# Who splits the weights in a hybrid layer's second group of projections

## The edit

GpSimd no longer makes the low halves of units 4 to 24 of this group (23 and 24 are the first two of the merge stage). VectorE makes them, at fixed places in its own program. The scaling of items 4 and 5 is parted from their low halves, and these now stand behind `hidden_out(0)`, the copy that TensorE's transpose needs. ScalarE writes the high half of a key item to both halves of the partitions, which VectorE did with a copy of its own.

```diff
@@ -2612,8 +2612,6 @@
                                                          in1=merge_bank(f), op0=ALU.add, op1=ALU.mult), (L, f))
             for f in range(len(MERGE)):
                 if MERGE_FIRST[f] // MERGE_STEP == k - 1 and (f == 0 or MERGE[f - 1][2] != MERGE[f][2]):
-                    if f == 0:
-                        dve.wait_ge(lo_ready, own[L, "uf"] + LEAD)
                     split_lo(dve, own[L, "uf"] + MERGE[f][2] + LEAD, early=True)
 
         def nsa_extra(L):
@@ -2746,8 +2744,11 @@
         def item_hi_act(act, L, n):
             act.wait_ge(scaled.sem, scaled.at((L, "rot", n)))
             for rows, side in SIDES:
-                dst = (nq_first, nq_second)[side][rows, n] if n < 4 else keys_hi[rows, side, n - 4]
-                op = act.activation(dst, item_scaled(n)[rows], ACT.Copy)
+                if n < 4:
+                    op = act.activation((nq_first, nq_second)[side][rows, n], item_scaled(n)[rows], ACT.Copy)
+                    continue
+                for half in (rows, OTHER[side]):
+                    op = act.activation(keys_hi[half, side, n - 4], item_scaled(n)[rows], ACT.Copy)
             part_hi.give(op, (L, "rot", n))
 
         def item_lo_dve(dve, order, L, n):
@@ -2761,7 +2762,6 @@
                         order.link(op)
                     continue
                 high = keys_hi[rows, side, n - 4].bitcast(F32)
-                order.link(dve.tensor_copy(keys_hi[OTHER[side], side, n - 4], high))
                 order.link(dve.tensor_tensor(keys_lo[rows, side, n - 4], src, high, ALU.subtract))
                 op = dve.tensor_tensor(keys_lo[OTHER[side], side, n - 4], src, high, ALU.subtract)
             h_ready.give(op, (L, "rot", n))
@@ -3193,15 +3193,23 @@
                             scaled.give(op, (L, "f", kv))
                         else:
                             order.link(op)
+
+            def low(p):
+                split_lo(dve, u + p, early=True)
+            dve.wait_ge(lo_ready, u + RING)
             for kv in range(2):
+                low(4 + kv)
                 split_value_dve(dve, (L, "f", kv), f_sum[kv][:], (f_hi, f1_hi)[kv][:], (f_lo, f1_lo)[kv][:])
             for n in range(ITEMS):
                 item_cosine_dve(dve, l, n)
                 if n:
                     item_sine_dve(dve, order, L, n - 1)
+                low(6 + n)
             item_sine_dve(dve, order, L, ITEMS - 1)
             order.sync()
+            low(12)
             inverses_dve(dve, L)
+            low(13)
             for t in range(4):
                 dve.wait_ge(evac_hi.sem, evac_hi.at(g + G_N + t))
                 order.link(dve.tensor_tensor(
@@ -3209,6 +3217,7 @@
                     bank(g + G_N + t)[:, 0:256].rearrange("p (a b n) -> p a b n", a=2, b=2),
                     nv_hi[:, t, :, 0:3:2, :].bitcast(F32), ALU.subtract))
                 evac.give(dve.tensor_copy(gt[:, t], bank(g + G_N + t)[:, 256:NAT2]), ("g", g + G_N + t))
+            low(14)
 
             def gate_hidden(n):
                 dve.wait_ge(prod.sem, prod.at(("g", g + G_Z[n])))
@@ -3236,18 +3245,29 @@
                 else:
                     scaled.give(op, (L, "gates"))
             gate_hidden(0)
+            low(15)
             scale_pair(2)
-            scale_pair(4)
+            low(16)
+            for n in (4, 5):
+                item_scale_dve(dve, order, L, n)
+            low(17)
             gate_hidden(1)
+            low(18)
             dve.wait_ge(h_ready.sem, h_ready.at((L, "rot", 3)))
             order.sync()
             hidden_out(0)
+            item_lo_dve(dve, order, L, 4)
             hidden_turned(0)
+            item_lo_dve(dve, order, L, 5)
+            for p in range(19, 23):
+                low(p)
             gate_hidden(2)
             dve.wait_ge(prod.sem, prod.at(("g", g + G_W[0])))
             evac.give(dve.tensor_copy(kcf[:, 0:NCMP], bank(g + G_W[0])[:, 0:NCMP]), ("g", g + G_W[0]))
+            low(23)
             hidden_out(1)
             hidden_turned(1)
+            low(24)
             key_norm_dve(dve, l)
             gate_hidden(3)
             key_rotate_dve(dve, order, L)
@@ -3343,9 +3363,8 @@
             ffn_pool(pool, "ffn3")
             first = own["by_gpsimd_2"]
             for l in range(2):
-                merge_units = own[("hy", l), "uf"] + LEAD
-                lows_gpsimd(pool, first, merge_units)
-                first = merge_units + MERGE_UNITS
+                lows_gpsimd(pool, first, own[("hy", l), "ub"] + RING)
+                first = own[("hy", l), "uf"] + LEAD + MERGE_UNITS
             lows_gpsimd(pool, first, own["units"])
 
         @block.tensor
```

## The program it belongs to

```python
proj = h @ w_in          # sb_q sb_k sb_v sb_z | n_q n_kc n_vc n_ks n_vs n_kw n_vw n_gate n_z ...
q = rope(rms_norm(split_heads(n_q, 8), q_norm_g), pos)
k_slc = rope(rms_norm(split_heads(n_ks, 2), k_norm_g[1]), pos)
k_win = rope(rms_norm(split_heads(n_kw, 2), k_norm_g[2]), pos)
# compressed keys and values: silu(blocks(n_kc or n_vc) @ cmp_w1 + b1) @ cmp_w2
# then attention over compressed, selected and windowed keys with q
```

## Where the time went without the edit

| | before |
|---|---|
| median of 3 runs | 3021.73 us (3021.05 to 3022.2) |
| profiled execution | 3025.34 us, span 3023.5 us, clock 0.984 |
| PE busy | 2882.8 us (95%) |
| DVE busy | 2134.4 us (71%) |
| ACT busy | 1415.1 us (47%) |
| POOL busy | 407.7 us (13%) |
| high half on ScalarE, one unit | 1.05 us |
| low half on VectorE, one unit | 1.22 us |
| low half on GpSimd, one unit | 2.47 us |
| 2041 to 2110 us (layer 0): PE, DVE, POOL busy | 69.00, 53.75, 24.80 us |
| 2110 to 2161 us (layer 0): PE, DVE, POOL busy | 41.97, 28.05, 28.34 us |

### One profiled run, no edit

The page is one execution under the profiler, slowest core; times in us unless marked ns, Lnnn a source line. Parts: engine busy times, 40 slices in busy tenths (PEclk is TensorE's granted clock), DMA queues, the critical chain, the costliest instruction groups (busy, mean ns, idle before and its releaser), DMA issues. The chain is left out here.

```text
span 3023.5 us, 44013 instructions
## 1 busy us (share of the span) xinstructions
PE 2882.8 (95%) x17402; PEld 2528.9 (84%) x17402; DVE 2134.4 (71%) x3227; ACT 1415.1 (47%) x2339; POOL 407.7 (13%) x303
## 2 busy tenths in 40 slices
PE   7999989999999999799899999999899999999999
PEld 7999879998889988577789988787788777867887
DVE  6888678887688876789487846277577533975763
ACT  4455234554245542466355632364545434545452
POOL 1100102000101100100300000403300233141003
PEclk9999999999999999899999999999999999999999
DMA  6765632665637645100235432302211232022113
GB/s 234 224 209 169 216 128 72 208 202 176 211 108 223 211 156 185 60 15 11 91 112 168 149 103 96 107 22 82 93 50 50 98 105 84 27 91 72 51 54 112
DMA packets 100253, 365.37 MB, mean 121 GB/s; under 512 B 11600, under 2 KB 12368, under 8 KB 99408
## 3 DMA queue, kind: packets, MB, share of 16 engines
q1 hardware_dynamic: 70784, 254.63, 24.4%
q0 software_dynamic: 25280, 92.29, 11.3%
q10 hardware_dynamic: 3984, 15.64, 1.5%
HBM read 354.12 MB, written 6.29 MB: 119 GB/s over the span
## 5 line engine op out<-in xcount | busy, mean ns | idle before, releaser
L440 ACT ACTIVATE w_hi<-raw 128x1024 fp32r<-128x1024 f32 x353 | 368.0, 1052 | 347.5 <-DMA raw<-stream_in 214.1
L461 POOL TENSOR_TENSOR w_lo<-raw,w_hi 128x1024 fp32r<-128x1024 f32 x115 | 283.5, 2473 | 1355.7 <-ACT w_hi L440 1355.7
L482 PE MATMUL psum<-h_hi,w_hi 128*128 128x256 f32 (+1 forms) x1632 | 366.0, 335 | 24.6 <-DVE h_lo L615 9.2
L482 PE MATMUL psum<-h_hi,w_lo 128*128 128x256 f32 (+1 forms) x1632 | 354.8, 328 | 0.0
L482 PE MATMUL psum<-h_lo,w_hi 128*128 128x256 f32 (+1 forms) x1632 | 353.3, 327 | 0.0
L455 DVE TENSOR_TENSOR w_lo<-raw,w_hi 128x1024 fp32r<-128x1024 f32 x238 | 289.6, 1220 | 74.5 <-ACT w_hi L440 74.3
L440 ACT ACTIVATE w_hi<-xr 128x1024 fp32r<-128x1024 f32 x200 | 211.4, 1057 | 234.7 <-DVE xr L1146 78.0
L482 PEld LDWEIGHTS psum<-h_hi,w_hi 128*128 128x128 f32 x1632 | 259.0, 191 | 66.8 <-DVE h_lo L615 14.8
L482 PE MATMUL psum<-t_hi,w_hi 128*128 128x256 f32 (+1 forms) x1536 | 285.0, 300 | 8.1 <-DVE a_lo L1063 5.3
L482 PE MATMUL psum<-t_hi,w_lo 128*128 128x256 f32 (+1 forms) x1536 | 281.6, 298 | 0.0
L482 PEld LDWEIGHTS psum<-h_hi,w_lo 128*128 128x128 f32 x1632 | 258.3, 189 | 27.6
(11 more groups left out here) (513 smaller groups left out, 5591.3 us busy)
## 6 DMA issues: line engine op xcount, KB each, us to landing
raw<-stream_in SPq DMA_DIRECT2D x353, 512.0 KB, 3.6
ada_raw<-ada_in POOLq DMA_DIRECT2D x128, 512.0 KB, 5.7
xr<-stream_in SPq DMA_DIRECT2D x120, 512.0 KB, 4.5
xr<-stream_in POOLq DMA_DIRECT2D x40, 512.0 KB, 5.8
ada_first<-ada_in POOLq DMA_DIRECT2D x4, 1024.0 KB, 17.0
ada_first<-ada_in SPq DMA_DIRECT2D x4, 1024.0 KB, 22.1
x_held<-X ACTq DMA_DIRECT2D x2, 2048.0 KB, 6.8
X<-x_held ACTq DMA_DIRECT2D x2, 2048.0 KB, 7.7
```

Of the source, the lines that this page charges most:

```text
L440: act.activation(w_hi[:, u % RING], tile, ACT.Copy, scale=-1.0 if u in negated else 1.0).then_inc(hi_ready, 1)
L461: pool.tensor_tensor(w_lo[:, u % RING], source[u][0], w_hi[:, u % RING].bitcast(F32), ALU.subtract).then_inc(lo_ready, 1)
L482: mm = pe.matmul(dst, w[wi], m[mi], start=(first and n == 0), stop=(last and n == total - 1), skip_group_check=skip)
```

## Measured

New time over old: 1.0074, so slower.

| | before | after |
|---|---|---|
| median | 3021.97 us (3021.05 to 3023.61, 4 runs) | 3046.12 us (3045.13 to 3047.74, 4 runs) |
| ratio to before | | 1.0074, 95% interval 1.0062 to 1.0086 |
| profiled execution: span, clock | 3023.5 us, 0.984 | 3043.2 us, 0.984 |

What follows compares the result with a forecast made beforehand. TensorE was taken to set the pace while its weight units are ready. Some 4.5 us a layer lost early and 0.5 later made about 5 a layer, 10 in two layers: 3031.5 us, range 3025.5 to 3037.

Steps and rivals of the forecast that it cites:

- The loop through the two staging buffers: First half: late low halves free buffers late, ScalarE stands ahead of f_hi, VectorE waits for f_hi; 2.0 and about 1 us.
- GpSimd fed TensorE early: Start of unit 4, the fifth: its low half now waits behind f_sum on VectorE, giving TensorE 2.3 us of new idle.
- The two staging buffers bring the delay back: Unit 6's high half blocks ScalarE ahead of f_hi, VectorE waits for f_hi ahead of unit 5's low half; 2.0 us.
- The next turn of the loop: Unit 7, the eighth, repeats the buffer wait: about 1 us more idle, some 4.5 us a layer in all.
- The forecast's own three terms: First-half idle of 2.3, 2.0 and about 1 us, put together at some 4.5 us a layer.
- The second half is about even: Keys' low halves leave the transpose's path, but the next dense unit waits behind both keys' splits; loss of 0.5 us.
- The other side: Early delay absorbed by 6.91 us of idle before the transpose, each layer gains 2 us: 3018 us; faster had chance 0.07.

## Afterwards

### Why the forecast was wrong

Forecast were 3031.5 us (3025.5 to 3037) and slower with a chance of 0.78. It came out slower, at 3046.12 us. The loop through the two staging buffers was there as forecast; its cost was set too low, as two further losses had no term in the sum. In what follows the first half of the group is units 0 to 7, the second half units 8 to 22.

**The main cause of the slowdown** is where the low halves of units 4 and 5 stand in VectorE's order: behind f_sum, and unit 5's behind the wait for f_hi too. In the changed kernel the first half of the group takes 61.8 and 62.0 us in the two layers, and 53.76 us before. With these two instructions alone put ahead of f_sum it took 53.76 us in both layers, VectorE making exactly as many low halves, and the kernel 1.0011 times the time before instead of 1.0074. The first halves hold 16.3 of the 19.7 us by which the profiled spans differ.

- *GpSimd fed TensorE early; on VectorE unit 4's low half stands behind f_sum and costs 2.3 us.* Right: TensorE waited 1.68 us, and started unit 4 2.23 us later into the group than before. f_sum took 4.27 us instead of 6.82 (forecast 4.5), and the three-operand instruction that had taken 2.81 us beside GpSimd took 0.73 (forecast 0.7).
- *The two staging buffers bring the delay back: ScalarE stands for unit 6 ahead of f_hi, VectorE for f_hi ahead of unit 5; 2.0 us more.* The path was right: 3.47 us from the end of the low half (2065.35) to ScalarE's start (2068.82; forecast 3.5), 10.40 us of ScalarE's and 6.55 us of VectorE's standing. Unit 5 came 1.36 us later still (forecast 2.0).
- *The next turn of the loop adds about 1 us, some 4.5 us a layer in all.* **This is the step that failed**, a term mis-sized. From unit 5 to unit 6 3.02 us were lost, and from unit 6 to the end of the half another 1.44: 8.05 us in all (2.23, 1.36, 3.02, 1.44). Of the 3.02 us, 0.68 are TensorE's wait for ScalarE, which had stood for unit 7's buffer. Two things were left out. The matmul of the third item writes a bank that the sine of the first must have read, and VectorE reaches this sine only behind f_lo, a cosine, unit 6's low half and another cosine: 2.31 us of waiting. And TensorE, busy 1.81 us of the 4.80 up to 2084.8, got a granted clock of 0.58 over the next 3.7 us, near the lower level of 1.2 GHz in place of 2.4 GHz, so the eight matmuls from 2084.82 took 3.85 us against 2.40 before. The forecast's own three terms sum to 5.3 us, and it was set down to 4.5 with no row for it.
- *The second half is about even, 0.5 us lost, with 1 us gained or lost as the bounds: the transpose comes earlier, unit 19's low half behind the keys takes it back.* Right in kind, and too small: the wait for the transpose fell from 6.91 to 2.24 us, that for unit 19 rose from 0.44 to 5.11, and the halves lost 1.1 and 2.3 us. With the key items' part of the change alone, GpSimd keeping all its units, they gained 2.7 and 3.6 us; with it and the units from 12 on moved to VectorE they lost 1.0 and 3.9. So the moved units, and not ScalarE's copies, take the gain back. Unit 19's low half put ahead of the keys' splits was not run.
- *The other side: the early delay is absorbed by the 6.91 us of idle later on.* It was not. That idle was TensorE's wait for VectorE, and VectorE was late too: with only units 4 to 11 moved the first halves took 61.9 and 62.0 us, the second ones 66.0 as before, and the kernel 1.0060 times the time before.

The traces account for 19.7 us. The other 4.4 us of the 24.2 between the medians are outside them, as the profiled execution before was 3.4 us slower than its median and the one after 1.0 us faster than its own. With 19.7 us alone the kernel would still lie above the forecast's range.

What was bought in the first half was real: VectorE's two-input instructions ran unhindered. It was worth nothing there, since TensorE had no wait in that half before. The Trainium skill, "SBUF — State Buffer", section "Who interferes with whom", says that a VectorE instruction with two inputs in SBUF contends with a GpSimd instruction that reads SBUF, and that one with at most one SBUF input, outside its 2-port modes, does not. This case's traces agree: f_sum (both inputs in SBUF) went from 6.82 to 4.27 us for eight, while the eight zk copies out of PSUM took 3.60 us before, where GpSimd ran beside the later ones, and 3.59 after.

### What to carry to other kernels

Moving work to an engine that does it twice as fast (1.22 us against 2.47) can cost time if that engine works its program in order: find, for each moved piece, when its place is reached and when the consumer needs it. If the piece also frees a buffer, follow the buffer round: fetch, the engine that stands for it, and what stands behind that engine's wait; with two buffers, as here, a late release comes back two units later. When a wait of TensorE is counted, look for its other inputs in the same queue and for the clock that the wait costs, and don't round the sum down.

The Trainium skill, "GPSIMD Engine Reference", section "Engine selection", sends elementwise work on a tile to VectorE, GpSimd being about twice as slow for two inputs. The trace agrees on the ratio, 2.47 to 1.22 us; the kernel was 0.74% slower all the same.

### What the runs showed of the hardware

In the kernel before, an instruction of VectorE with both inputs in SBUF that met a running one of GpSimd ended 0.6 us behind it and took the whole stall at once: 2.81 instead of 0.73 us for a three-operand instruction of 544 elements, 2.83 instead of 0.69 us for 512 elements on 64 partitions. The GpSimd instructions that they met:

```profile
2053.74 2.61 POOL L461 TENSOR_TENSOR w_lo<-raw,w_hi 128x1024 fp32r<-128x1024 f32 x1 [77.08 <-ACT w_hi L440]
...
2126.85 2.40 POOL L461 TENSOR_TENSOR w_lo<-raw,w_hi 128x1024 fp32r<-128x1024 f32 x1 [0.92 <-ACT w_hi L440]
```

They ended at 2056.35 and 2129.25, VectorE's at 2056.93 and 2129.80. Two such stalls in the keys' low halves, 2.1 and 2.0 us, stood in VectorE's order ahead of the copy that the transpose waited for, and they went with the change. The forecast had no term for TensorE's clock after short waits inside a dense stretch: it was 0.58 over 3.7 us, worth 1.4 us, after 3 us of idle in the 4.8 before. With no wait in the first half, as before or with units 4 and 5 split earlier, it was 1.00 throughout.
